# State space layers: the product of decay weights and scores on GpSimd instead of VectorE

**Profiler page.** One profiled execution on the slowest core, in us unless ns is written; L12 is line 12 of the kernel. 1 busy time (PEld: TensorE's weight loads), 2 busy tenths in 40 slices (PEclk: granted clock), 3 DMA queues, 4 the chain that ended last, 5 costly groups with the idle time before them and its releaser, 6 DMA issues. The chain is left out here.

```text
span 1953.8 us, 28058 instructions
## 1 busy us (share of the span) xinstructions
PE 1869.9 (96%) x10767; PEld 1168.7 (60%) x10767; DVE 864.2 (44%) x2160; ACT 604.7 (31%) x1424; POOL 119.3 (6%) x100
## 2 busy tenths in 40 slices
PE   9989999999999888899999999999999999999998
PEld 7877764444777555644445887644437877764343
DVE  4699234442203346254432364344425699243342
ACT  3489121111112216321112334211113489121111
POOL 0233000000100000000000000000000233000000
PEclk9999999999999878999999999999999999999999
DMA  9888959999927877689999468799998788969998
GB/s 329 259 303 260 364 209 392 420 421 408 310 87 267 293 247 313 253 307 422 421 421 344 150 203 329 287 394 421 420 412 253 241 297 264 367 240 392 421 421 329
DMA packets 243166, 629.63 MB, mean 322 GB/s; under 512 B 14184, under 2 KB 169112, under 8 KB 193352
## 3 DMA queue, kind: packets, MB, share of 16 engines
q1 hardware_dynamic: 231176, 613.88, 84.1%
q0 software_dynamic: 2368, 8.48, 1.4%
q10 hardware_dynamic: 9472, 5.28, 0.9%
HBM read 600.39 MB, written 35.56 MB: 325 GB/s over the span
## 5 line engine op out<-in xcount | busy, mean ns | idle before, releaser
L771 PE MATMUL bank<-uT,ring 128*128 128x264 f32 x1280 | 296.1, 390 | 3.1 <-DVE s_xbc L1106 3.1
L771 PEld LDWEIGHTS bank<-uT,ring 128*128 128x128 f32 x1280 | 241.7, 191 | 50.4 <-issue 7.0
L1834 PE MATMUL bank<-late,e_room 128*64 128x512 f32 x1152 | 252.8, 593 | 5.3 <-DMA late<-in_moe_w 5.3
L1834 PE MATMUL bank<-ring,e_room 128*64 128x512 f32 x832 | 185.2, 595 | 5.7 <-DMA ring<-in_moe_w 5.0
L1834 PEld LDWEIGHTS bank<-late,e_room 128*64 128x64 f32 x1152 | 82.2, 137 | 165.3 <-issue 156.2
L1669 DVE TENSOR_TENSOR e_room<-e_room,bank 128x512 f32<-128x512 f32 x32 | 22.0, 688 | 352.3 <-PE bank L1834 352.3
L1884 PE MATMUL bank<-late,e_room 128*64 128x512 f32 x640 | 143.1, 595 | 4.1 <-DMA late<-in_moe_w 3.3
L1834 PEld LDWEIGHTS bank<-ring,e_room 128*64 128x64 f32 x832 | 58.8, 137 | 117.0 <-issue 116.5
L868 PE MATMUL bank<-s_xbc,ring 128*128 128x264 f32 x512 | 117.5, 390 | 3.8 <-ACT s_xbc L1013 3.8
L2009 ACT ACTIVATE e_room<-bank 128x512 f32<-128x512 f32 x32 | 19.1, 597 | 324.1 <-PE bank L1834 324.0
L3262 PE MATMUL bank<-uT,ring 128*128 128x264 f32 x512 | 117.2, 388 | 0.0
(11 more groups left out here) (556 smaller groups left out, 2483.8 us busy)
## 6 DMA issues: line engine op xcount, KB each, us to landing
late<-in_moe_w SPq DMA_DIRECT2D x224, 1024.0 KB, 18.8
ring<-in_moe_w SPq DMA_DIRECT2D x148, 1024.0 KB, 14.9
ring<-in_m_w_in SPq DMA_DIRECT2D x40, 1024.0 KB, 9.4
late<-in_ssm SPq DMA_DIRECT2D x32, 512.0 KB, 7.2
out_ssm_s<-late SPq DMA_DIRECT2D x32, 512.0 KB, 3.9
ring<-in_m_w_out SPq DMA_DIRECT2D x16, 1024.0 KB, 9.1
late<-in_cache_cmp SPq DMA_DIRECT2D x64, 256.0 KB, 4.6
ring<-in_h_w_in SPq DMA_DIRECT2D x16, 1024.0 KB, 5.7
```

The source lines that it names most:

```text
L771: mm = nc.tensor.matmul(bank[p % 3][:, 0:T], W.view(s, KT, 256)[:, k, c:c + 128], uT[:, k], start=(k == 0), stop=(k == KT - 1))
L1834: mm = nc.tensor.matmul(bank[b][CAP * j:CAP * j + CAP, :], xg[:, EK // 2 * h + k, CAP * j:CAP * j + CAP], rows_of(p, key)[:, k], start=(h ...
```

**Timings so far.**

- time, median of 3 runs (range): 1958.51 us (1954.16 to 1964.2)
- profiled execution: time, span: 1955.64 us, 1953.8 us
- TensorE (PE) busy: 1869.9 us, 96%
- VectorE (DVE) busy: 864.2 us, 44%
- ScalarE (ACT) busy: 604.7 us, 31%
- GpSimd (POOL) busy: 119.3 us, 6%
- GpSimd's multiply in `read_state`, 128x1024: x32, 75.6 us, mean 2361 ns
- GpSimd's mask, 128x1024: x16, 17.2 us, mean 1095 ns
- `attend` on VectorE, 128x1024: x16, 1210 to 2464 ns, median 1218 ns

**Computes.**

```python
seg = acum[:, :, :, None] - acum[:, :, None]
decay = jnp.exp(jnp.where(tri, seg, -jnp.inf))
cb = jnp.einsum('bclgn,bcsgn->bclsg', cc, bc)
y_diag = jnp.einsum('bclsg,bclsgh,bcsghp->bclghp', cb, decay, xdt)
```

**Modification.**

`attend` goes from VectorE's queue to GpSimd's, the same instruction on the same operands. There unit 0's stands behind the six reads of the projection stage; that of unit u + 1 behind the first `read_state` of unit u. It waits for the scores' copy once, which VectorE's queue had no wait for.

```diff
+                def attend(u):
+
+                    g = u // 2
+                    pool.wait_ge(*decayed.at(u + 1))
+                    if u == 0:
+                        pool.wait_ge(*cb_copied.at(2))
+                    nc.gpsimd.tensor_tensor(acb[:, u % ABUF], acb[:, u % ABUF],
+                                            cb[:, u % 2, 128 * g:128 * g + 128].rearrange("p (o l) -> p o l", o=1).to_broadcast([128, 8, 128]),
+                                            ALU.mult).then_inc(*att_done.one())
...
                 i = len(IN_X)
+                attend(0)
                 for u in range(UNITS):
-                    for _ in range(IN_Z[u]):
+                    for k in range(IN_Z[u]):
                         read_state(i)
                         i += 1
+                        if k == 0 and u + 1 < UNITS:
+                            attend(u + 1)
+                    if IN_Z[u] == 0 and u + 1 < UNITS:
+                        attend(u + 1)
                     if u >= 1 and u + ABUF - 1 < UNITS:
                         mask(u + ABUF - 1)
...
-                def attend(u):
-
-                    g = u // 2
-                    dve.wait_ge(*decayed.at(u + 1))
-                    nc.vector.tensor_tensor(acb[:, u % ABUF], acb[:, u % ABUF],
...
-                attend(0)
                 i = len(IN_X)
                 for u in range(UNITS):
                     if u + 1 < UNITS:
                         weigh(u + 1)
                     if u >= 1:
                         take_rows(u - 1)
-                    if u + 1 < UNITS:
-                        attend(u + 1)
                     if u % 2:
                         end_state(u // 2)
                     for _ in range(IN_Z[u]):
```

More of the change, by code:

```diff
@@ L1156, in weigh @@
                     ins.then_inc(*x_weighed.one())
-                def attend(u):
-                    g = u // 2
-                    dve.wait_ge(*decayed.at(u + 1))
-                    nc.vector.tensor_tensor(acb[:, u % ABUF], acb[:, u % ABUF],
-                                            cb[:, u % 2, 128 * g:128 * g + 128].rearrange("p (o l) -> p o l", o=1).to_broadcast([128, 8, 128]),
-                                            ALU.mult).then_inc(*att_done.one())
                 def end_state(g):
```

**Effect.** Change in run time: +0.3%.

The changed kernel takes 1962.46 us (median of 18 runs, 1954.52 to 1974.45) where the kernel before takes 1957.65 us (18 runs, 1950.38 to 1966.26). The ratio is 1.003, with a 95% interval of 1.0015 to 1.0044: slower by some 6 us (4.8 us between the medians), between 3 and 9.

A forecast was written before the change was run, and what follows sets the result against it. The prediction took TensorE as busy 96% of the span, waiting for VectorE where the change acts. Some 16 us lost against 11 us shed gave 5 us per layer, 10 us in two: 1968 us, between 1958 and 1976.

The forecast's parts named there:

- The mechanism: VectorE beside GpSimd: its operations on two SBUF operands stand still until GpSimd's instruction ends; reduces and PSUM reads do not.
- The sum: Per state space layer: some 16 us lost by VectorE against some 11 us shed, 5 us to the bad.
- the first multiply's stretch: First unit: extra time of VectorE's first multiply, about 1.2 us, counted among the 11 us shed.
- the two that were put at 1 us: Two of a layer's eight units, where VectorE was to lose 1 us, against about 2.4 us in six.
- Whatever VectorE gains or loses TensorE gains or loses: First state space layer, up to about 160 us: VectorE is hardly ever idle, so TensorE follows it; gaps some 7 us.
- the strongest way to the other side: Moved multiply falls beside reduces, weighing and row adds; VectorE keeps 11 us, TensorE recovers most of 7 us per layer: 1946 us.
- The first row products 2 us later, "within the 5": First unit: row products start about 2 us later, behind the projection stage's last read; included in 5 us per layer.

**Why the prediction came out as it did.**

Each state space layer works in eight units. In each of them TensorE makes the row products, which need the result of the moved multiply and VectorE's row add of the unit before. "The units" below is the stretch from the start of the z tile ahead of the first row products to the start of the output projection, once in each of the two layers: 85.0 and 84.7 us before the change, 87.9 us in both after it.

**The main cause, shown.** The change makes the kernel slower because GpSimd's multiplies hold up VectorE, and VectorE sets the pace of the first four units: in layer 0 the row products of the fourth start 0.14 us behind VectorE's row add before the change and 0.15 us behind it after. With the multiplies left on VectorE and eight further ones of the same size added on GpSimd, whose result nobody waits for, the kernel took 1982.87 us against 1958.75 us: the price of having them on GpSimd is some 10 us in the units of each layer. The changed kernel, in which VectorE's own eight are gone as well, has 7 us of them back (units of 87.9 us, against 94.8 us with both and 85.0 us before).

**The mechanism, right.** The prediction said that VectorE's operations on two SBUF operands stand still until GpSimd's instruction ends, and that reduces and reads of PSUM do not. In the changed kernel a state step (eight instructions, 2.18 us alone) that took 3.38 us beside the end of one GpSimd read took 5.46 us beside a read and the moved multiply. An addition of 128x32 elements, 0.19 us alone, took 2.28 us and ended as GpSimd's multiply ended (153.09 and 153.03 us). Reduces stayed at 1.21 us, and the weighing, which reads PSUM, at 1.27 us. The Trainium skill's page "SBUF — State Buffer", section "Who interferes with whom", states it as a rule: a VectorE instruction with two SBUF inputs contends with a GpSimd instruction that reads SBUF, one with at most one, outside the modes that use two ports, does not. This case's trace agrees, by the 2.28 and the 1.21 us.

**The sum, right in its sign and too large.** The prediction set 16 us of stand-still against 11 us shed, 5 us per layer. VectorE shed 8 x 1.21 and the first multiply's stretch of 1.25, which is 10.9 us, as forecast; in its queue, where the record of one instruction overlaps the next by some 0.08 us, the eight took 10.3 us. The added stand-still is 13.3 us in layer 0 (2.70, 2.08, 2.10, 2.09, 0.12, 2.09, 0 and 2.09 us by unit, each the stretch after less the stretch that the same work had before) and 14.1 us in layer 3. So the mis-sized term is the stand-still: six units cost 2.2 us instead of 2.4 us, and of the two that were put at 1 us one cost nothing and the other 0.1 us in layer 0 and 1.0 us in layer 3. In layer 0 the net over the eight units is 3.0 us; at the fourth unit it stood at 3.2 us, and that is what counted, since the units grew by 2.9 and 3.2 us.

**"Whatever VectorE gains or loses TensorE gains or loses", too simple.** It held up to the fourth unit of layer 0: by then VectorE had lost 9.0 us of stand-still and shed 5.8 us, its row add came 3.15 us later than before, and the row products behind it 3.16 us later. Behind that, what VectorE lost and shed no longer moved the units, since VectorE then waits for TensorE and ScalarE itself (0.92, 1.19 and 0.94 us in the later units of the changed kernel). On the side of the gain it fails early. The prediction put TensorE's gaps at 7 us per layer; they were 6.9 us in layer 0 and 4.2 us in layer 3. With the multiplies left out altogether TensorE won 3 us in each layer, because it then waits 2.95 us for ScalarE's copy of the state. So the strongest way to the other side, 1946 us, was not there to be had: that kernel took 1953.62 us.

**The first row products 2 us later, "within the 5", right.** The gap ahead of them went from 2.75 to 4.63 us. With the first multiply alone put back on VectorE it was 2.74 us again, and the units still took 88.3 and 87.7 us: in layer 0 TensorE then waits 1.85 us at the second unit and 3.38 us at the third, where the changed kernel waits for nothing and 2.48 us.

**The clock, not foreseen.** Behind the gap of 4.63 us the granted clock was 0.53 and 0.50, and the products and the tile took 1.6 us longer than at full clock. With the gap filled by other matmuls they ran at full clock and the units were no shorter (89.16 and 87.95 us, against 87.90 and 87.91), so this is not what the change loses: TensorE has to wait for VectorE either way. In layer 3 of the kernel before, the clock fell by itself behind the gap of 2.75 us and cost 2.9 us, and yet the fourth unit's row products start 41.65 us after the z tile, against 41.66 us in layer 0.

**The total.** The units lost 2.9 and 3.2 us, and the end of layer 0's mixer another 1.25 us, where TensorE waits 3.11 us instead of 1.91 us for ScalarE's work behind the last gate; in layer 3 that end lost 0.2 us. That makes 7.5 us in this pair of traces, and the timed ratio says 3 to 9 us. Why that end lost more in layer 0 than in layer 3 stays open. The forecast, 1968 us, is 5.5 us above the measured 1962.46 us. Of this 0.9 us lies in the median of three runs that it started from (1958.51 us, against 1957.65 us in 18 runs); the rest fits the stand-still, which was set too high by 2 to 3 us per layer.

**What to carry to other kernels.**

A multiply moved from VectorE to GpSimd is not gone from VectorE when both engines read SBUF: look up in the timeline what VectorE would do in that very time, and count it as lost where that has two SBUF operands, as kept where it is a reduce or reads PSUM. Here a multiply of 1.2 us shed cost 2.1 us of stand-still in most units, so a GpSimd that is busy 6% of the time was no free room. And before moving work to relieve an engine, leave the work out once: here that gave 3 us per layer as the most that any place for it could win.

**What the runs showed of the hardware.**

- While GpSimd's instructions follow each other without a pause, VectorE gets one waiting operation through between two of them: in the changed kernel the three operations of the gate (three VectorE instructions, each waiting for the one ahead) ended at 150.77, 153.09 and 155.19 us, the first two just as GpSimd's read (150.73) and its multiply (153.03) ended, the third 1.1 us behind the end of the mask (154.08).
- The mask, which reads one operand, holds VectorE as well: the last operation of the gate, 1.26 us alone, took 2.07 us beside it when the mask began first (152.99 us, the operation 153.12).
- GpSimd is held up in its turn where VectorE began first. In the kernel with eight further multiplies on GpSimd the same operation of the gate ran from 158.57 to 159.83 us and took its 1.26 us, and the mask that began at 158.64 us took 2.14 us instead of 1.09. In the changed kernel GpSimd mostly came first: its moved multiply took 2.35 to 2.41 us, its read 2.35 to 2.37 us, and one mask in each layer 1.54 us.
- A gap of TensorE of the same length has either outcome for the clock. In layer 0 of the kernel before, the row products behind a gap of 2.75 us took 1.09 us at a granted clock of 1.00, in layer 3 of the same execution, behind a gap of 2.75 us, 1.98 us at 0.50.
